# Expert weights read in 16 KB lines, with the rows gathered between gate and up and the final squares taken by block

## The chip, the cores and the metric

The kernel runs on one core of one Trainium2 chip. The metric is the device time of one execution in microseconds, as the median over runs of the same compiled program.

## The reference, cut to what matters

One decoder layer over 256 tokens of width 2048, all in float32. The change touches its second half: a norm, a router, and a mixture of 32 SwiGLU experts, two of them for each token.

```python
x = x + merged @ w_out[l]
h2 = rms_norm(x, norm2_w[l])
x = x + hierarchical_moe(h2, ...)          # router: top-1 group, top-2 expert inside it
return rms_norm(x, final_norm_w)
# one expert, on the rows xb of the tokens routed to it:
a = silu(xb @ w_gate[e]) * (xb @ w_up[e])  # w_gate, w_up: 2048 x 512
y = a @ w_down[e]                          # w_down: 512 x 2048
```

One expert has three matrices of 4 MiB, 12.58 MB together, and every expert is read once.

## The kernel before, in words

The first part is the dense half of the layer: `w_in`, state-space branch, attention, projections and `w_out`. It ends with a residual sum for every block of 512 columns n and every 128 tokens t (DVE, L1254), written in a permuted order into `h2p`; POOL copies it back into `x_t` (L813), TensorE turns it (L1741) and multiplies it by the router weights (L1752). A chain of small DVE operations then makes a table of items. An item is one expert with up to 32 of its tokens. The table here has one item more than there are experts, since one expert has more than 32 tokens.

The expert stage is a loop over these items on every engine. TensorE's order within an item: gate (L1816, two halves of 8 blocks), two transposes of the scatter weights (L1824), up (L1816, two halves), the gathering of the next item's rows by a selection matrix (`gather`, L1783), sums over the four row groups (L1832), turning the gathered rows (L1789), turning the activation (L1839), then `down(n)` for four blocks n (L1850), mixed with `scatter(n)` (L1864 and L1865), whose results DVE adds to `x_t` (L1428). A matmul here takes one block of 128 rows of a weight matrix. ScalarE copies the gate product out of PSUM, then the gathered rows (L748), takes the sigmoid (L750), and rounds the down products (L754).

Weights come through six slots of 2 MiB, `EXP_SLOT`: gate in slots 3 and 0, up in 1 and 5, down in 4 and 2. In the profile slot 3 is named `s`, slots 4 and 5 `r`, slots 0 to 2 `ring`. So one expert fills all six, and a slot is filled for the next expert when TensorE has finished with it. SyncE issues the transfers in the order gate, gate, up, up, down, down (L453), and before each it waits for `item_chunk`, which TensorE counts up chunk by chunk: the first down chunk after `down(1)`, the second after `down(3)`. The queue is served in this order. An item that uses the same expert as the one before it loads nothing.

A chunk's line, which is the longest contiguous piece of one transfer, is 8 KB for gate and up (four rows of 512 numbers, two such pieces for each partition) and 4 KB for down (half a row, four pieces for each partition).

After the loop ScalarE squares both halves of `x_t` with a running sum (L758), DVE makes the factor (L1442 to L1445), multiplies (L1450), and SyncE stores.

Of the kernel before, what the change touches and what calls it, by code (L numbers as in the profile page):

```python
# [9 lines left out]
ALU = mybir.AluOpType  # L10
# [4 lines left out]
P = 128  # L15
D = 2048
# [62 lines left out]
def hybrid_block(nc, a, out):  # L79
    ctx = ExitStack()  # L80
    with ctx:
# [24 lines left out]
        par = sb("par", [P, 1056])  # L106
# [57 lines left out]
        w1c, w2c = pv(16), pv(16)  # L164
        ss = pv(8)
        lamv = pv(8)
        assert o[0] <= 1056
# [68 lines left out]
        def raw_half(hc):  # L236
# [9 lines left out]
        h2p = h_t.rearrange("p t (n j d) -> p t n j d", n=4, j=4)  # L246
        h2T = [(sml, ypk)[n // 2][:, (n % 2) * W:(n % 2 + 1) * W].rearrange("p (k t) -> p k t", k=4) for n in range(4)]
# [42 lines left out]
            "gb_in hi_ok lo_ok half_used alo_ok si_ok istep sc_ps sc_free item_chunk moe_ok fss_done "  # L290
# [17 lines left out]
        A_JOBS = 7  # L308
        N_UT, N_A = 2 + 4, 2 + 4 + 7 * NQ
# [59 lines left out]
        def _(sp):  # L369
            sp.dma_start(ang[0:KT, 0:P], a["norm1_w"][0].rearrange("(k p) -> k p", k=KT)).then_inc(S["w1_in"], 16)  # L370
# [3 lines left out]
            for p in range(N_PIECE):  # L374
# [9 lines left out]
                if p == RAW + 9:  # L384
                    for n in range(4):
                        for name, dst in (("group", rwv[:, 4 * n:4 * n + 4, 0:NG]), ("expert", rwv[:, 4 * n:4 * n + 4, NG:NG + NE])):
                            sp.dma_start(dst, a[f"router_{name}_w"][0, n * BLK:(n + 1) * BLK].rearrange("(p j) e -> p j e", j=4)
                                         ).then_inc(S["rw_in"], 16)
# [52 lines left out]
            def expert_chunks(e):  # L441
                for name in ("expert_w_gate", "expert_w_up"):
                    w = a[name][0, e].rearrange("e (n p j) f -> p (e n) (j f)", n=4, j=4)
                    for c in range(2):
                        yield w[:, 2 * c:2 * c + 2, :], "k"
                w = a["expert_w_down"][0, e].rearrange("e (k p) n -> p (e k) n", k=FK)
                for c in range(2):
                    yield w[:, :, c * W:(c + 1) * W], "d"

            def fill(c, src, kind):  # L450
                s_ = EXP_SLOT[c]
                dst = slot(s_).rearrange("p (k n) -> p k n", k=2 if kind == "k" else FK)
                sp.dma_start(dst, src).then_inc(full[s_], 16)  # L453
# [29 lines left out]
        def _(act):  # L483
# [4 lines left out]
            act.dma_start(w2c.rearrange("p (n j) -> p n j", n=4), a["norm2_w"][0].rearrange("(n p j) -> p n j", n=4, j=4)).then_inc(S["w2_in"], 16)  # L488
# [234 lines left out]
            for n in range(4):  # L723
                for t in range(TT):
# [4 lines left out]
                    act.activation(bcw[:, m % 4 * BLK:(m % 4 + 1) * BLK], h2[:, t, n * BLK:(n + 1) * BLK], ACT.Square,  # L729
# [34 lines left out]
        def _(pool):  # L764
# [55 lines left out]
        def _(v):  # L820
# [11 lines left out]
            v.tensor_copy(w1c, pb[6][:, 0:KT]).then_inc(S["w1_ok"], 1)  # L832
# [404 lines left out]
            def h2T_out(n):  # L1237
                for i in range(2):
                    bank = v_bank()
                    v.tensor_tensor(h2T[n][:, 2 * i:2 * i + 2], bank[:].rearrange("p (k t) -> p k t", k=2),  # L1240
                                    bc(w2c[:, 4 * n + 2 * i:4 * n + 2 * i + 2], 2, T), ALU.mult).then_inc(S["v_free"], 1)
# [3 lines left out]
            for n in range(4):  # L1245
# [651 lines left out]
```

## Time and profile before

| | |
|---|---|
| median of 3 runs | 1692.6 us (1690.71 to 1694.11) |
| the profiled execution: its own time, and its span | 1691.4 us, 1689.7 us |
| expert stage, from the first gate product to the last scatter | 709.4 to 1676.7 us |
| busy share: TensorE, VectorE, ScalarE, GpSimd | 82%, 54%, 33%, 3% |
| granted TensorE clock, mean of the span | 0.94 |
| HBM read | 515.4 MB |

The span is the time from the first to the last instruction; what the execution's own time has beyond it (1.7 us) lies around the program. The first 40% of the span is the dense half. From there on the DMA row of the profile is full.

### The profile page before, as it was taken

How to read it: one execution, taken by the hardware profiler on the slowest of the kernel's cores; microseconds unless marked ns; L12 is line 12 of the kernel's file. 1: busy time of each engine (PE TensorE's matmuls, PEld its weight loads, DVE VectorE, ACT ScalarE, POOL GpSimd, SP SyncE). 2: the span in 40 equal slices, each digit the busy share in tenths (PEclk: the TensorE clock that was granted, in tenths of full speed). 3: DMA queues.
4: the chain of work that ended last, by engine and by line, in shares of the span. 5: the costliest groups of instructions: out<-in, count | busy, mean ns of one | idle time of the engine just before them, and what ended most of it. 6: DMA issues, size and time to landing. Idle time of an engine off the chain costs nothing.

```text
span 1689.7 us, 23428 instructions
## 1 busy us (share of the span) xinstructions
PE 1388.2 (82%) x8519; PEld 783.8 (46%) x8520; DVE 911.2 (54%) x1782; ACT 559.4 (33%) x788; POOL 43.4 (3%) x62
## 2 busy tenths in 40 slices
PE   6999999999989999787767777677778777677674
PEld 5788887777877888422222222222222222222221
DVE  3799787377656654444443534435354435345353
ACT  5554454456544333122222212122222222122222
POOL 5000000000000001000000000000000000000000
PEclk9999999999999999799998989989999989989997
DMA  8743665645554655699999999999969999999995
GB/s 235 164 150 100 191 195 169 189 149 151 173 200 155 244 199 207 246 420 416 418 418 416 419 416 419 418 417 419 416 265 418 419 416 419 417 418 419 416 419 216
DMA packets 143325, 522.61 MB, mean 309 GB/s; under 512 B 20256, under 2 KB 24672, under 8 KB 110128
## 3 DMA queue, kind: packets, MB, share of 16 engines
q1 hardware_dynamic: 141200, 519.11, 80.2%
q0 software_dynamic: 1264, 1.83, 0.4%
q10 hardware_dynamic: 816, 1.06, 0.2%
q8 instruction: 29, 0.48, 0.1%
q14 instruction: 16, 0.13, 0.0%
HBM read 515.41 MB, written 2.10 MB: 306 GB/s over the span
## 4 chain that ended last, share of the span: by engine, by line
PE 45%; DMA 42%; DVE 5%; ACT 4%; issue 2%; SPq 1%; DVEq 0%; POOL 0%; ACTq 0%
DMA r<-in_expert_w_up 40%; PE pb L1520 17%; PE pb L1667 11%; PE pb L1816 7%; PE pb L1850 2%; DMA ring<-in_expert_w_up 2%; PE pb L1783 1%; PE pb L1864 1%; DVE ring_r L857 1%; PE pb L1555 1%; PE pb L1564 1%; SPq L453 1%; ACT ring_r L497 1%; ACT r L629 1%; PE pb L1865 1%
## 5 line engine op out<-in xcount | busy, mean ns | idle before, releaser
L1520 PE MATMUL pb<-ring_r,ht_r 128*128 128x512 f32 x1024 | 327.6, 401 | 5.8 <-DVE ring_r L857 4.5
L1520 PEld LDWEIGHTS pb<-ring_r,ht_r 128*128 128x128 f32 x1024 | 192.1, 192 | 48.7 <-issue 7.7
L857 DVE TENSOR_TENSOR ring_r<-ring,ring_r 128x1024 fp32r<-128x1024 f32 x128 | 155.4, 1223 | 62.9 <-ACT ring_r L497 59.4
L497 ACT ACTIVATE ring_r<-ring 128x1024 fp32r<-128x1024 f32 x128 | 134.6, 1058 | 162.9 <-PE pb L1520 137.3
L1428 DVE TENSOR_TENSOR xa<-xa,pb 128x512 f32<-128x512 f32 x264 | 169.1, 681 | 9.5 <-PE pb L1865 9.1
L1864 PE MATMUL pb<-z_r,ht_r 128*128 128x512 f32 x264 | 125.1, 474 | 43.8 <-PE pb L1850 20.9
L754 ACT ACTIVATE z_r<-pb 128x512 fp32r<-128x512 f32 x132 | 78.8, 597 | 244.3 <-PE pb L1850 244.3
L1421 DVE TENSOR_TENSOR ypk_r<-pb,z_r 128x512 fp32r<-128x512 f32 x132 | 91.3, 692 | 123.6 <-ACT z_r L754 123.6
L1816 PE MATMUL pb<-r,ht 128*32 128x512 f32 x528 | 89.3, 809 | 72.9 <-DMA r<-in_expert_w_up 72.9
L1816 PE MATMUL pb<-ring,ht 128*32 128x512 f32 x1056 | 127.6, 600 | 8.1 <-DMA ring<-in_expert_w_up 8.1
L1864 PEld LDWEIGHTS pb<-z_r,ht_r 128*128 128x128 f32 x264 | 51.7, 196 | 175.6 <-DVE xa L1428 109.7
L1409 DVE COPY z<-pb 128x512 f32<-128x512 f32 x33 | 22.8, 692 | 203.8 <-PEq L1820 203.8
L748 ACT ACTIVATE z<-pb 128x512 f32<-128x512 f32 x33 | 19.7, 597 | 299.1 <-PE pb L1783 299.1
L1865 PE MATMUL pb<-ypk_r,ht_r 128*128 128x512 f32 x264 | 105.8, 401 | 0.0
L1520 PE MATMUL pb<-ring_r,bcw_r 128*128 128x512 f32 x256 | 103.3, 404 | 0.0
L646 ACT ACTIVATE r_r<-ring 128x2048 fp32r<-128x2048 f32 x35 | 66.9, 1916 | 109.2 <-DMA ring<-in_w_out 46.7
L1520 PE MATMUL pb<-ring_r 128*128 128x512 f32 x256 | 100.4, 392 | 0.0
L1850 PE MATMUL pb<-r,z 128*32 128x512 f32 x528 | 86.7, 788 | 15.4 <-DVE z L1417 15.4
L1171 DVE TENSOR_TENSOR ring_r<-ring,r_r 128x2048 fp32r<-128x2048 f32 x35 | 79.8, 2309 | 24.8 <-ACT r_r L646 24.4
L1667 PE MATMUL pb<-r_r,z_r 128*128 128x512 f32 x224 | 88.2, 394 | 0.0
L1783 PE MATMUL pb<-z,ht 128*32 128x512 f32 x544 | 74.6, 671 | 14.9 <-PE pb L1816 10.2
L1816 PE MATMUL pb<-s,ht 128*32 128x512 f32 x528 | 65.2, 612 | 24.3 <-issue 23.0
(346 smaller groups left out, 1836.6 us busy)
## 6 DMA issues: line engine op xcount, KB each, us to landing
ring<-in_w_in SPq DMA_DIRECT2D x128, 512.0 KB, 3.7
s<-in_expert_w_gate SPq DMA_DIRECT2D x32, 2048.0 KB, 21.5
ring<-in_expert_w_gate SPq DMA_DIRECT2D x32, 2048.0 KB, 23.3
ring<-in_expert_w_up SPq DMA_DIRECT2D x32, 2048.0 KB, 25.9
r<-in_expert_w_up SPq DMA_DIRECT2D x32, 2048.0 KB, 26.7
r<-in_expert_w_down SPq DMA_DIRECT2D x32, 2048.0 KB, 22.8
ring<-in_expert_w_down SPq DMA_DIRECT2D x32, 2048.0 KB, 22.5
ring<-in_w_out SPq DMA_DIRECT2D x8, 2048.0 KB, 7.9
```

Source lines behind the costliest of these rows:

```text
L497: act.activation(ring_r[:, hi_piece(p)], ring[:, raw_piece(p)], ACT.Copy).then_inc(S["whi_ok"], 1)
L857: v.tensor_tensor(ring_r[:, raw_piece(p)], ring[:, raw_piece(p)], ring_r[:, hi_piece(p)].bitcast(F32), ALU.subtract).then_inc(S["wlo_ok"], 1)
L1171: v.tensor_tensor(raw_half(hc)[1], raw_half(hc)[0], r45_r[:, hi_slot(hc)].bitcast(F32), ALU.subtract).then_inc(S["lo_ok"], 1)
L1421: v.tensor_tensor(ys_lo[:, n], pb[5 + n % 2][:], ys_hi[:, n].bitcast(F32), ALU.subtract).then_inc(S["dn_lo"], 1)
L1428: v.tensor_tensor(xs, xs, pb[(7, 1)[m % 2]][:], ALU.add).then_inc(S["sc_free"], 1)
L1520: ins = pe.matmul(pb[b0 + t][:], x_, w_[:, kk, :], start=(kt == 0 and j == 0), stop=(kt == KT - 1 and j == 2))
L1667: ins = pe.matmul(pb[b0 + t][:], x_, w_[:, kk, :], start=(first and kk == 0 and j == 0), stop=(last and kk == HK - 1 and j == 2))
L1783: ins = pe.matmul(pb[0][32 * n:32 * n + 32, :], sel[:, t], h2b[n][:, t].rearrange("p j d -> p (j d)"), start=(t == 0), stop=(t == TT - 1))
L1816: ins = pe.matmul(pb[2 + part][32 * g_:32 * g_ + 32, :], xT[:, kt % 4, kt // 4, :], wv[:, kk, :], start=(kt < 4), stop=(kt >= KT - 4))
L1850: ins = pe.matmul(pb[5 + n % 2][32 * k:32 * k + 32, :], aTe[:, k, :], wv[:, k, (n % 2) * BLK:(n % 2 + 1) * BLK], start=True, stop=True)
L1864: pe.matmul(bank, swt[:, t * P:(t + 1) * P], ys_hi[:, n], start=True, stop=False)
L1865: pe.matmul(bank, swt[:, t * P:(t + 1) * P], ys_lo[:, n], start=False, stop=True).then_inc(S["sc_ps"], 1)
```

## The change

1. Gate and up: a transfer now takes for each partition one contiguous piece of eight rows (16 KB); partition p holds the rows 16p to 16p+15 of the matrix. Down: partition p holds the rows 4p to 4p+3, and a transfer takes two of them (16 KB). Each transfer is still 2 MiB; the partition's pieces lie 32 KB apart in memory.
2. The column order of the rows follows: the residual sum (L1254 before) is written in place and in order into `x_t`, and POOL makes the permuted copy `h2m`, which the gathering reads; the first gathering therefore waits for POOL (`acc_ok`). The gate and up products are copied out of PSUM with a step of four. The norm's weights are loaded once more, as rows, at the program's head, and the router weights in two transfers of short lines in place of eight.
3. Down: `down(n)` needs rows of both slots for every n, so `down(0)` waits for both transfers, and both slots are given back after `down(3)`.
4. The gathering of the next rows stands between gate and up.
5. A sigmoid of one column at the head of each item loads the function table there.
6. The final squares go by block of 512 columns, each waiting only for its own block; DVE adds up the eight sums.

```diff
@@ expert_chunks and fill (SyncE)
-                    w = a[name][0, e].rearrange("e (n p j) f -> p (e n) (j f)", n=4, j=4)
+                    w = a[name][0, e].rearrange("e (p c m) f -> p (e c) (m f)", c=2, m=CH)
                     for c in range(2):
-                        yield w[:, 2 * c:2 * c + 2, :], "k"
-                w = a["expert_w_down"][0, e].rearrange("e (k p) n -> p (e k) n", k=FK)
+                        yield w[:, c:c + 1, :], "g"
+                w = a["expert_w_down"][0, e].rearrange("e (p k) n -> p (e k) n", k=FK)
                 for c in range(2):
-                    yield w[:, :, c * W:(c + 1) * W], "d"
+                    yield w[:, 2 * c:2 * c + 2, :], "k"
...
@@ head of the program and router weights (SyncE)
-            sp.dma_start(ang[0:KT, 0:P], a["norm1_w"][0].rearrange("(k p) -> k p", k=KT)).then_inc(S["w1_in"], 16)
+            for n in range(2):
+                sp.dma_start(ang[n * KT:(n + 1) * KT, 0:P], a[f"norm{n + 1}_w"][0].rearrange("(k p) -> k p", k=KT)).then_inc(S["w1_in"], 16)
...
+                    for name, dst in (("group", rwv[:, :, 0:NG]), ("expert", rwv[:, :, NG:NG + NE])):
+                        sp.dma_start(dst, a[f"router_{name}_w"][0].rearrange("(k p) e -> p k e", k=KT)).then_inc(S["rw_in"], 16)
...
@@ ScalarE
             with act.Fori(0, n_items) as i:
+                act.activation(ang[:, 16:17], ident[:, 0:1], ACT.Sigmoid)
                 act.wait_ge(S["gate_ps"], i + 1)
-                act.activation(gu[:, 0], pb[2][:], ACT.Copy).then_inc(S["gate_sb"], 1)
+                act.activation(gu[:, 0].rearrange("p (k j) -> p k j", k=FK), pb[2][:].rearrange("p (j k) -> p k j", k=FK), ACT.Copy).then_inc(S["gate_sb"], 1)
...
-            act.wait_ge(S["moe_ok"], 1)
-            for t in range(TT):
-                act.activation(h2[:, t, :], x_t[:, t, :], ACT.Square, accum_out=ss[:, t:t + 1]).then_inc(S["fss_done"], 1)
+            for n in range(4):
+                act.wait_ge(S["sc_free"], n_items * 8 + 2 * n + 1)
+                for t in range(TT):
+                    cols = slice(n * BLK, (n + 1) * BLK)
+                    act.activation(h2[:, t, cols], x_t[:, t, cols], ACT.Square, accum_out=sq8[:, t, n:n + 1]).then_inc(S["fss_done"], 1)
...
@@ GpSimd and VectorE, residual sum
-                    pool.tensor_copy(x_t[:, t, n * BLK:(n + 1) * BLK].rearrange("p (d j) -> p j d", j=4), h2p[:, t, n]).then_inc(S["acc_ok"], 1)
+                    pool.tensor_copy(h2m[n][:, t], x_t[:, t, n * BLK:(n + 1) * BLK].rearrange("p (q m) -> p m q", m=KT)).then_inc(S["acc_ok"], 1)
...
-                    v.tensor_tensor(h2p[:, t, n].rearrange("p j d -> p d j"), x_t[:, t, cols].rearrange("p (d j) -> p d j", j=4),
-                                    pb[2 * (n % 2) + t][:].rearrange("p (d j) -> p d j", j=4), ALU.add).then_inc(S["out_free"], 1)
+                    v.tensor_tensor(x_t[:, t, cols], x_t[:, t, cols], pb[2 * (n % 2) + t][:], ALU.add).then_inc(S["out_free"], 1)
...
@@ VectorE, end
+            steps(v.tensor_reduce(ss[:, 0:2], sq8, AX.X, ALU.add))
...
@@ TensorE
             pe.wait_ge(S["sel_ok"], 1)
+            pe.wait_ge(S["acc_ok"], 8)
             gather()
...
                         ins.then_inc(S["swt_ps"], 1)
-                pe.wait_ge(S["sel_ok"], i + 2)
-                gather()
+                        pe.wait_ge(S["sel_ok"], i + 2)
+                        gather()
...
                 def down(n):
-                    if n % 2 == 0:
-                        s_ = EXP_SLOT[4 + n // 2]
-                        pe.wait_ge(full[s_], loads * 16 + 16 * FILLS[s_])
+                    if n == 0:
+                        for s_ in (EXP_SLOT[4], EXP_SLOT[5]):
+                            pe.wait_ge(full[s_], loads * 16 + 16 * FILLS[s_])
...
                     for k in range(FK):
+                        wv = slot(EXP_SLOT[4 + k // 2])[:, (k % 2) * D:(k % 2 + 1) * D]
                         ins = pe.matmul(pb[5 + n % 2][32 * k:32 * k + 32, :], aTe[:, k, :],
-                                        wv[:, k, (n % 2) * BLK:(n % 2 + 1) * BLK], start=True, stop=True)
+                                        wv[:, n * BLK:(n + 1) * BLK], start=True, stop=True)
                     ins.then_inc(S["dn_ps"], 1)
-                    if n % 2:
+                    if n == 3:
                         pe.wait_ge(S["dn_ps"], i * 4 + n + 1)
-                        pe.sem_inc(S["item_chunk"], 1)
+                        pe.sem_inc(S["item_chunk"], 2)
```

TensorE in one item of the loop before, from the second half of up to `down(0)` (`r` and `ring` are slots; the 32x512 product of `z` and `ht` is the gathering, the 32x128 one the sums):

```order
2292 L1816 MATMUL pb<-r,ht 32x512 [waits slot5_full]
2293 L1816 MATMUL pb<-r,ht 32x512 x7
2294 L1819 REGISTER_ALU
2295 L1826 REGISTER_ALU [waits item_chunk]
2296 L1783 MATMUL pb<-z,ht 32x512 [waits sel_ok]
2297 L1783 MATMUL pb<-z,ht 32x512 x7
2298 L1832 MATMUL pb<-z,wp 32x128 [waits up_sb,gate_sb]
2299 L1832 MATMUL pb<-z,wp 32x128 x7
2303 L1839 MATMUL pb<-ident,ht 128x128 [waits ag_ok]
2304 L1850 MATMUL pb<-r,z 32x512 [waits slot4_full,at_ok]
2305 L1850 MATMUL pb<-r,z 32x512 x7
```

The same engine in the changed loop, from the end of gate to `down(0)`:

```order
2287 L1828 MATMUL pb<-ident,ht 128x128 [waits item_chunk,swr_ok]
2288 L1828 MATMUL pb<-ident,ht 128x128
2290 L1786 MATMUL pb<-z,ht 32x512 [waits sel_ok]
2291 L1786 MATMUL pb<-z,ht 32x512 x7
2293 L1820 MATMUL pb<-ring,ht 32x512 [waits slot1_full]
2295 L1820 MATMUL pb<-r,ht 32x512 [waits slot5_full]
2296 L1820 MATMUL pb<-r,ht 32x512 x7
2298 L1836 MATMUL pb<-z,wp 32x128 [waits item_chunk,up_sb,gate_sb]
2303 L1843 MATMUL pb<-ident,ht 128x128 [waits ag_ok]
2304 L1854 MATMUL pb<-r,z 32x512 [waits slot2_full,slot4_full,at_ok]
2305 L1854 MATMUL pb<-r,z 32x512
2306 L1854 MATMUL pb<-ring,z 32x512 x2
```

The gathering has moved from behind up to ahead of it, and the first product of `down(0)` waits for slots 4 and 2, where it waited for slot 4 alone.

ScalarE in one item before, from the loop's head to the sigmoid:

```order
195 L743 ACT_TABLE_LOAD
196 L743 ACTIVATE z<-pb 128x512
198 L745 ACTIVATE ht<-pb 128x256
199 L748 ACTIVATE z<-pb 128x512
200 L750 ACT_TABLE_LOAD
201 L750 ACTIVATE z<-pb 128x128
```

And in the changed loop:

```order
194 L744 ACT_TABLE_LOAD
195 L744 ACTIVATE ang<-ident 128x1
197 L746 ACTIVATE z<-pb 128x512
199 L748 ACTIVATE ht<-pb 128x256
200 L751 ACTIVATE z<-pb 128x512
201 L753 ACTIVATE z<-pb 128x128
```

Of two table loads for each item one is left, and none stands between the copy of the gathered rows and the sigmoid.

## Rows read from the trace of the kernel before

**Rows 1.** The page's slices, 40 equal ones: DMA busy tenths and GB/s
```profile
DMA  8743665645554655699999999999969999999995
GB/s 235 164 150 100 191 195 169 189 149 151 173 200 155 244 199 207 246 420 416 418 418 416 419 416 419 418 417 419 416 265 418 419 416 419 417 418 419 416 419 216
```

**Rows 2.** The chain that ended last, expert stage: start, us, what
```profile
738.42 3.68 PE pb L1816 x32
...
764.47 3.68 PE pb L1816 x32
...
772.32 24.98 DMA r<-in_expert_w_up
...
1191.62 27.34 DMA r<-in_expert_w_up
```

**Rows 3.** Stages: length, busy time of five engines, granted clock, DMA share, GB/s
```profile
716.00:1218.00 502.00, 373.88 (x2589) 121.97 (x2585) 221.52 (x494) 116.39 (x190) 0.00 (x0) 0.92 1.02 418
1246.00:1660.00 414.00, 307.23 (x2134) 100.40 (x2129) 182.88 (x407) 95.06 (x154) 0.00 (x0) 0.92 1.02 418
1228.00:1243.00 15.00, 12.89 (x77) 4.24 (x70) 10.40 (x23) 3.74 (x6) 0.00 (x0) 0.90 0.05 10
```

**Rows 4.** The same view of two shorter stretches, one after the other
```profile
1128.00:1137.00 9.00, 6.52 (x52) 1.93 (x52) 0.97 (x2) 2.16 (x3) 0.00 (x0) 0.81 1.03 412
1138.00:1156.00 18.00, 15.61 (x98) 5.18 (x98) 11.01 (x25) 4.63 (x8) 0.00 (x0) 0.91 1.01 422
```

**Rows 5.** Timeline of one item: start, us, engine, line, out<-in
```profile
1116.42 0.37 SPq L453 DMA_DIRECT2D ring<-in_expert_w_down  x1
...
1128.63 3.50 PE L1816 MATMUL pb<-r,ht 128*32 128x512 f32 x16 [2.38 <-DMA r<-in_expert_w_up]
...
1138.24 3.25 PE L1850 MATMUL pb<-r,z 128*32 128x512 f32 x16 [0.47 <-DVE z L1417]
```

**Rows 6.** Timeline around the item that loads nothing
```profile
1219.01 1.92 PE L1816 MATMUL pb<-r,ht 128*32 128x512 f32 x16 [3.05 <-DMA r<-in_expert_w_up]
...
1221.25 1.92 PE L1783 MATMUL pb<-z,ht 128*32 128x512 f32 x16 [0.31 <-PE pb L1816]
...
1223.91 1.28 ACT L750 ACT_TABLE_LOAD   x1
...
1227.03 3.30 PE L1850 MATMUL pb<-r,z 128*32 128x512 f32 x16 [0.47 <-DVE z L1417]
...
1239.13 1.92 PE L1816 MATMUL pb<-s,ht 128*32 128x512 f32 x16 [0.69 <-issue]
...
1241.26 0.39 SPq L453 DMA_DIRECT2D s<-in_expert_w_gate  x1
```

**Rows 7.** Timeline of the last item and the end
```profile
1655.04 3.64 PE L1816 MATMUL pb<-r,ht 128*32 128x512 f32 x16 [3.06 <-DMA r<-in_expert_w_up]
...
1665.72 1.92 PE L1850 MATMUL pb<-r,z 128*32 128x512 f32 x16 [0.47 <-DVE z L1417]
...
1674.54 0.20 ACT L755 ACTIVATE z<-ident 128x1 f32<-128x1 f32 x1
...
1678.65 1.89 ACT L758 ACTIVATE z<-xa 128x2048 f32<-128x2048 f32 x1
```

**Rows 8.** Timeline, end of the dense half and first gathering
```profile
662.60 0.62 ACT L729 ACTIVATE bcw<-z 128x512 f32<-128x512 f32 x1
...
683.90 2.01 DVE L1254 TENSOR_TENSOR z<-xa,pb 128x512 f32<-128x512 f32 x2 [16.94 <-PE pb L1667]
...
685.04 2.11 POOL L813 COPY xa<-z 128x512 f32<-128x512 f32 x2 [22.32 <-DVE z L1254]
...
702.64 3.64 PE L1783 MATMUL pb<-z,ht 128*32 128x512 f32 x16 [4.63 <-DVE ht L1364]
```

**Rows 9.** The page's costliest groups: the sum that writes in place
```profile
L1428 DVE TENSOR_TENSOR xa<-xa,pb 128x512 f32<-128x512 f32 x264 | 169.1, 681 | 9.5 <-PE pb L1865 9.1
```

**Rows 10.** Timeline, head of the program
```profile
0.79 0.41 SPq L370 DMA_DIRECT2D ang<-in_norm_w  x1
```

More of the change, by code:

```diff
@@ L105, in hybrid_block @@
         sml = sb("sml", [P, 2048])
-        par = sb("par", [P, 1056])
+        par = sb("par", [P, 1072])
         bcw = sb("bcw", [P, 2048])
@@ L163, in hybrid_block @@
         a8 = pv(128)
-        w1c, w2c = pv(16), pv(16)
+        w12, w2c = pv(32), pv(16)
+        w1c, w2r = w12[:, 0:KT], w12[:, KT:2 * KT]
         ss = pv(8)
         lamv = pv(8)
-        assert o[0] <= 1056
+        assert o[0] <= 1072
         p32 = ypk[0:32, 1408:1792]
@@ L246, in hybrid_block @@
         h2p = h_t.rearrange("p t (n j d) -> p t n j d", n=4, j=4)
+        h2m = [h_t.rearrange("p t (m q) -> p t m q", m=KT)[:, :, :, 32 * n:32 * n + 32] for n in range(4)]
         h2T = [(sml, ypk)[n // 2][:, (n % 2) * W:(n % 2 + 1) * W].rearrange("p (k t) -> p k t", k=4) for n in range(4)]
@@ L308, in hybrid_block @@
         A_JOBS = 7
+        SC0 = 6
         N_UT, N_A = 2 + 4, 2 + 4 + 7 * NQ
@@ L384, in _ @@
                 if p == RAW + 9:
[L385 to L388, printed above, removed]
+                    for name, dst in (("group", rwv[:, :, 0:NG]), ("expert", rwv[:, :, NG:NG + NE])):
+                        sp.dma_start(dst, a[f"router_{name}_w"][0].rearrange("(k p) e -> p k e", k=KT)).then_inc(S["rw_in"], 16)
                 if p == 4 * PPC + RAW - 1:
@@ L442, in expert_chunks @@
                 for name in ("expert_w_gate", "expert_w_up"):
-                    w = a[name][0, e].rearrange("e (n p j) f -> p (e n) (j f)", n=4, j=4)
+                    w = a[name][0, e].rearrange("e (p c m) f -> p (e c) (m f)", c=2, m=CH)
                     for c in range(2):
-                        yield w[:, 2 * c:2 * c + 2, :], "k"
-                w = a["expert_w_down"][0, e].rearrange("e (k p) n -> p (e k) n", k=FK)
+                        yield w[:, c:c + 1, :], "g"
+                w = a["expert_w_down"][0, e].rearrange("e (p k) n -> p (e k) n", k=FK)
                 for c in range(2):
-                    yield w[:, :, c * W:(c + 1) * W], "d"
+                    yield w[:, 2 * c:2 * c + 2, :], "k"
             def fill(c, src, kind):
                 s_ = EXP_SLOT[c]
-                dst = slot(s_).rearrange("p (k n) -> p k n", k=2 if kind == "k" else FK)
+                dst = slot(s_).rearrange("p (k n) -> p k n", k=2 if kind == "k" else 1)
                 sp.dma_start(dst, src).then_inc(full[s_], 16)
@@ L831, in _ @@
             v.wait_ge(S["w1_ps"], 1)
-            v.tensor_copy(w1c, pb[6][:, 0:KT]).then_inc(S["w1_ok"], 1)
+            v.tensor_copy(w12, pb[6][:, 0:2 * KT]).then_inc(S["w1_ok"], 1)
             v.wait_ge(S["w1_ok"], 1)
@@ L1387, in _ @@
             v.sem_inc(S["up_sb"], 1)
-            v.sem_inc(S["sc_free"], 1)
+            v.sem_inc(S["sc_free"], 1 + SC0)
             v.wait_ge(S["acc_ok"], 8)
@@ L1392, in _ @@
                 v.wait_ge(S["swt_ps"], i + 1)
-                v.wait_ge(S["sc_free"], i * 8 + 1)
+                v.wait_ge(S["sc_free"], i * 8 + 1 + SC0)
                 for t in range(TT):
@@ L1437, in _ @@
                 accumulate(3)
-            v.wait_ge(S["sc_free"], n_items * 8 + 1)
-            v.sem_inc(S["moe_ok"], 1)
-            v.wait_ge(S["fss_done"], 2)
+            v.wait_ge(S["sc_free"], n_items * 8 + 1 + SC0)
+            v.wait_ge(S["fss_done"], 8)
+            steps(v.tensor_reduce(ss[:, 0:2], sq8, AX.X, ALU.add))
             steps(v.tensor_scalar(ss[:, 2:4], ss[:, 0:2], 1.0 / D, NORM_EPS, ALU.mult, ALU.add))
             v.sem_inc(S["froot_done"], 1)
-            v.wait_ge(S["fss_done"], 3)
+            v.wait_ge(S["fss_done"], 9)
             steps(v.reciprocal(ss[:, 6:8], ss[:, 4:6]))
@@ L1472, in _ @@
             pe.wait_ge(S["ident_ok"], 1)
-            pe.wait_ge(S["w1_in"], 16)
-            pe.transpose(pb[6][:, 0:KT], ang[0:KT, 0:P], ident[0:KT, 0:KT]).then_inc(S["w1_ps"], 1)
+            pe.wait_ge(S["w1_in"], 32)
+            pe.transpose(pb[6][:, 0:2 * KT], ang[0:2 * KT, 0:P], ident[0:2 * KT, 0:2 * KT]).then_inc(S["w1_ps"], 1)
             def x_turn(n):
@@ L1748, in logits @@
                 if n == 0:
-                    pe.wait_ge(S["rw_in"], 16 * 8)
+                    pe.wait_ge(S["rw_in"], 16 * 2)
                 for k in range(4):
@@ L1835, in _ @@
                 pe.wait_ge(S["xg_sb"], i + 2)
-                pe.wait_ge(S["sc_free"], i * 8 + 1)
+                pe.wait_ge(S["sc_free"], i * 8 + 1 + SC0)
                 gather_turn()
@@ L1861, in scatter @@
                         if m >= 2:
-                            pe.wait_ge(S["sc_free"], i * 8 + m)
+                            pe.wait_ge(S["sc_free"], i * 8 + m + SC0)
                         bank = pb[(7, 1)[m % 2]][:]
```

13 lines of the change are left out of this document (6 added, 7 removed).

## The prediction

> **What bounds the kernel now.** I read the page's slices first. From the eighteenth on, the DMA engines are full in every slice but one, at 416 to 420 GB/s, and in that one they move 265 [rows 1]. That is the expert stage, 57% of the span. So the first question is whether TensorE or the transfers set its pace. The chain that ended last answers it: after two items in which only TensorE's work stands (738.42 to 764.47, an item of 26.05 us) it becomes a row of waits for the second up chunk. The first of them ends at 772.32 + 24.98 = 797.30, the last before the break at 1191.62 + 27.34 = 1218.96, and there are 14 periods between them: 30.12 us for an expert [rows 2]. An expert is six transfers of 2.097 MB, 12.58 MB, and 12.58 MB in 30.12 us is 418 GB/s, which is what the stage view shows for 502 us and again for 414 us [rows 3]. TensorE alone would need 26.05 us, so about 4 us of each item are waits. Where PE shows 80% busy it is not the bound here: its waits move, the rate of the transfers does not.
>
> Two places are not bound in this way. Between 1228 and 1243 us almost nothing is transferred (10 GB/s) [rows 3]: all slots are full and waiting for TensorE, because the item that starts at 1239.13 uses weights that are already there, and the next slot comes free only after its first gate chunk, when SyncE issues at 1241.26 [rows 6]. And after the last transfer, TensorE's down products, the squares and the store are all that is left [rows 7].
>
> **The change, part by part.**
>
> *Longer lines.* The slots are served in the order gate, up, down, so a window of time can be given to one kind. While down chunks (4 KB lines) come in, the engines move 412 GB/s, while gate and up chunks (8 KB lines) come in, 422 [rows 4]. I take the second and get the first from the period, since a short window cuts lines at its edges: four chunks at 422 are 8.389 MB / 422 = 19.88 us, which leaves 10.24 us of 30.12 for the two down chunks, 409.6 GB/s. Over 16 engines an 8 KB line then costs 16 x 8192 B / 422 GB/s = 310.6 ns and a 4 KB line 160.0 ns. Two short lines cost 9.4 ns more than one long one, so 9.4 ns are paid for each line and the rest goes with the bytes. A 16 KB line by this is 2 x 310.6 - 9.4 = 611.8 ns, or 428.5 GB/s, and an expert 29.37 us. Saved: 0.75 us for each of the 31 experts that are loaded inside the stage (17 at full rate before the break, 14 after), **-23.4 us**. With 412 for down the cost of a line is 7.5 ns, the expert 29.46 us and the saving 20.5. No row shows a line of 16 KB. If nothing but bytes counted, an expert would take 12.58 MB / 435 GB/s = 28.9 us and 37 us would go; if it went no faster than 8 KB lines, 29.82 us and 9 us would go. I take the straight line through the two sizes that are measured.
>
> The Trainium skill (DMA: Bandwidth & Descriptors, Bandwidth) measures 425 GB/s for a 16 MB load; at that rate an expert would be 29.61 us and the sum 7.6 us less gain than mine. No run here shows that size yet.
>
> *Down waits for both chunks, and gives both slots back at the end.* Three things follow. (a) In the steady stretch: after the second down chunk has landed, the next expert's four gate and up chunks are in the queue, 4 x 4.9 = 19.6 us of transfers. `down(0)` to the release at `down(3)` took from about 1108.1 (one period of 30.12 ahead of 1138.24) to 1116.42, 8.3 us [rows 5]. So the two down transfers are issued 11 us ahead of the point at which the queue would run dry. And TensorE's chain needs 26 us for an item against 29.4: cost nothing. The cover is these 11 us; were they gone, every microsecond later would come 31 times. (b) At the break: before, `down(0)` began 8.02 us after the second up chunk's first product (1219.01 to 1227.03) [rows 6], without the second down chunk. Now it begins when that has landed, two chunks of 4.9 us after the up chunk, at 9.8 us. Everything up to the first gate product of the next item, and with it the next transfer, is **1.8 us** later. (c) In the first item, which runs before the queue is filled, both down transfers are issued after `down(3)`, 4.9 us after the first was before; the four chunks ahead end at about 716 + 19.6 = 735.6 and the release comes at about 734.6 (3.8 us ahead of the next gate product at 738.42 [rows 2], as 1227.03 + 8.3 stands to 1239.13 [rows 6]), too short before it to have the next lines flowing: **+0.5 us**, between 0 and 1.
>
> *Gathering earlier, table earlier.* TensorE's gathering (1.92 us) [rows 6] no longer stands between up and the sums; of it 1.2 us were on the way, since the copy of up takes 0.7 meanwhile. The table load of 1.28 us [rows 6] goes from the same way, of which about 0.9 counted. Both shorten the way to `down(0)` by 2 us, and it then waits 2 to 4 us for the second down chunk, in every item and in the last one too. So they are worth **0**: what they save is given to a wait. They are the reserve that keeps (a) true. The copies out of PSUM with a step of four may take more than 0.6 us each (the strided sum below takes 1.0 for one in place of 0.68); they lie under the same wait.
>
> *The last item.* The second up chunk lands at 1655.04, `down(0)` starts at 1665.72, 10.68 later, as TensorE's clock was low in between (16 products in 3.64 us, against 1.92 for the same sixteen at the full clock) [rows 7]. Now it starts 9.8 later. But it comes out of a wait, and after one the pair `down(0)`, `down(1)` takes 3.25 us [rows 5] where it had 1.92 [rows 7]: -0.9 + 1.3 = **+0.4 us**.
>
> *Squares by block.* ScalarE is free from 1674.54 + 0.20. Eight squares of 512 columns at 0.61 each (the next one of this kind starts 0.62 after it [rows 8]) end at about 1679.8, against 1680.54 for the two long ones [rows 7]; the last block's own data come at 1676.7, before its turn. DVE's extra sum of eight columns costs some 0.3. **-0.4 us**. It looks like 2.6 us if only the last block counted, but the eight are bound by ScalarE itself.
>
> *Dense end.* Two residual sums took 2.01 us with the strided write; in place they are 0.68 each [rows 9], overlapped 1.3, and TensorE's turns wait for them at the last block [rows 8]. **-0.7 us**. The first gathering now waits for POOL, whose last two copies start at 685.04 and take 2.1; the gathering starts at 702.64 [rows 8], so 15 us cover it even at several times that duration: 0.
>
> *Head.* One more small transfer ahead of the x loads, at 0.41 us for the issue [rows 10]: **+0.4 us**. The router weights come in 4096 short lines in place of 1024, while dense work runs: the DMA row shows 3 to 8 tenths there [rows 1], and eight issues become two. 0, with 1 us either way.
>
> Sum: -23.4 + 1.8 + 0.5 + 0 + 0.4 - 0.4 - 0.7 + 0.4 = **-21.4 us**, from the profiled execution's 1691.4 to 1670.0. That execution is 1.2 us below the median of 1692.6, so for the median I say **1671.2 us**.
>
> **The rivals.**
>
> *The lines are cut.* If the hardware moved 16 KB lines as pieces of 8 KB, an expert would be 29.82 us: -9.3 in place of -23.4, time 1685. For it: no line over 8 KB is in any transfer here, so nothing shows that one is moved whole. Against it: 8 KB lines are moved faster than 4 KB ones, so there is no cut at 4 KB.
>
> *The pitch, slower than before.* The partitions' pieces now lie 32 KB apart, before 8 KB; engines that run in step could then ask the same part of memory. If that costs as much as the short lines did, and all six chunks go at 409.6 GB/s, an expert is 30.72 us, +18.6 in place of -23.4, time 1713. It decides from the point where an expert takes more than 30.12 - 2.0 / 31 = 30.06 us (the other terms are +2.0). For it: down was the slower kind, and its pieces too left gaps (4 KB of each 8). Against it: `w_in` has rows of 8192 numbers, so its lines lie 32 KB apart too, and the dense half has no bound of this kind. The Trainium skill (DMA: Bandwidth & Descriptors, Latency and other measured facts) has row pitches of large powers of two halving the rate, at 4 MiB, a fifth lost at 2 MiB and next to nothing at 512 KiB; 32 KB is far below that, so by that table the rate stays.
>
> *The queue runs dry.* If the late release cost all its 11 us of cover, the time would be TensorE's: an item of landing wait plus down (8.3) plus the rest. It would need the way through an item to grow from 26 us to over 29.4. The new order of the copies, the clock (0.92 on average in this stage [rows 3]) and the wait for both chunks all work on it. At 30 us an item: -3.7 + 2.0, time 1691, no difference.
>
> **How the numbers follow.** Forecast, straight line within 4 us: 60%. Cut at 8 KB, or a gain between that and the forecast, as by the skill's rate (1679 to 1686): 22%. Pitch: 10%. Dry queue: 4%. Still faster than the forecast, towards bytes alone (1657): 4%. The range 1664 to 1687 holds the first two and part of the last, some 83%. The measurement can tell 0.2%, 3.4 us, from no change: faster 0.87, same 0.03, slower 0.10.
>
> **What would show it.** GB/s in the slices of the stage at 427 to 430, and alike in windows of any kind: the first step. The chain's waits on the second down chunk in place of the second up one, 29.4 us apart: the second. Packets of 16 KB in the count, and the count about 40,000 lower for the stage (24,576 in place of 65,536 lines): whether lines are whole. A DMA gap at the break about 2 us longer. `down(0)` started by DMA. I am wrong if the rate stays at 422 or falls, or if slices within the stage show gaps.

## The result: faster by 1.24%, as forecast, and the profile after

| | before | changed |
|---|---|---|
| median of four runs each, same chip | 1691.65 us (1690.58 to 1694.11) | 1671.32 us (1669.77 to 1672.89) |
| profiled execution: own time, span | 1691.4, 1689.7 us | 1672.07, 1670.3 us |
| mean granted clock | 0.94 | 0.921 |

The ratio is 0.9876, with a 95% interval of 0.9864 to 0.9888. The forecast was 1671.2.

The page of the changed kernel has the slices and the packet count:

```profile
DMA  8743665655654656599999999999959999999994
GB/s 235 161 158 99 183 191 169 187 163 143 198 177 176 223 180 252 206 389 428 431 428 428 428 430 428 428 427 431 428 244 429 427 428 431 428 428 429 430 427 208
DMA packets 101917, 522.61 MB, mean 313 GB/s; under 512 B 19792, under 2 KB 24224, under 8 KB 76912
```

Where [rows 1] had 416 to 420 GB/s, there are 427 to 431. The DMA engines were as full before, so this is not a gap closed: the same bytes take less engine time. The page of before counts 143,325 packets; there are 41,408 fewer now.

The stage and four short stretches in the windows view (length; busy time of TensorE, its weight loads, VectorE, ScalarE, GpSimd; granted clock, DMA share, GB/s):

```profile
770.00:1190.00 420.00, 308.52 (x2159) 106.05 (x2155) 183.64 (x411) 80.35 (x156) 0.00 (x0) 0.87 1.01 429
1110.00:1119.00 9.00, 7.70 (x62) 2.58 (x66) 5.41 (x16) 1.81 (x6) 0.00 (x0) 1.00 1.02 433
1120.00:1128.00 8.00, 3.53 (x41) 1.35 (x33) 2.12 (x5) 0.28 (x1) 0.00 (x0) 0.83 1.01 430
1128.00:1137.00 9.00, 7.73 (x40) 2.26 (x40) 4.18 (x7) 1.85 (x4) 0.00 (x0) 0.77 1.01 431
1218.00:1233.00 15.00, 13.36 (x80) 4.29 (x72) 10.39 (x23) 3.88 (x6) 0.00 (x0) 0.90 0.08 16
```

The stretch from 1120 us lies mostly in down chunks (the second of them lands at 1129.01), the two of 9 us mostly in up and in gate chunks. They differ by 3 GB/s and down is not the slowest, where [rows 4] have down 10 below the rest. The last row is the break: still almost nothing is moved.

The chain that ended last (start, us, what), from one landing of the second down chunk to the next, and then the first and the last of its DMA rows at full rate before the break:

```profile
784.91 20.88 DMA ring<-in_expert_w_down
...
1108.50 0.33 SPq L455
1108.94 20.07 DMA ring<-in_expert_w_down
1129.14 3.37 PE pb L1854 x16
...
1137.03 0.33 SPq L455
1137.47 20.92 DMA ring<-in_expert_w_down
1158.53 3.64 PE pb L1854 x16
...
1197.27 19.84 DMA ring<-in_expert_w_down
```

The first ends at 805.79, the last at 1217.11: 14 periods of 29.38 us, where [rows 2] give 30.12. The chain now waits for the second down chunk and passes through down and its release. The waits of TensorE in the same stretch (us in total, times, longest) say it again:

```profile
PE pb L1854 <- DMA ring<-in_expert_w_down: 59.9, 14, 4.9
```

In the timeline the break and the last item look so:

```profile
1217.24 1.07 PE L1854 MATMUL pb<-r,z 128*32 128x512 f32 x2 [3.88 <-DMA ring<-in_expert_w_down]
...
1229.33 1.92 PE L1820 MATMUL pb<-s,ht 128*32 128x512 f32 x16 [0.75 <-issue]
...
1231.45 0.34 SPq L455 DMA_DIRECT2D s<-in_expert_w_gate  x1
...
1645.24 1.07 PE L1854 MATMUL pb<-r,z 128*32 128x512 f32 x2 [4.50 <-DMA ring<-in_expert_w_down]
...
1656.85 1.29 DVE L1432 TENSOR_TENSOR xa<-xa,pb 128x512 f32<-128x512 f32 x2 [0.23 <-PE pb L1869]
...
1660.41 0.61 ACT L763 ACTIVATE z<-xa 128x512 f32<-128x512 f32 x1
...
1662.11 4.87 DVE L1453 SCALAR_TENSOR_TENSOR xa<-xa,par,bcw 128x1024 f32<-128x1024 f32 x4
```

From the last landing before the break (1217.11) to the next transfer it is 14.3 us. Before, the second down chunk landed, by the forecast's 10.24 us for two down chunks, at 1218.96 + 10.24 = 1229.20, and the next transfer was issued at 1241.26 [rows 6], 12.1 later: the break is 2.3 us longer.

### The profile page after: what moved, and what is told of

Its sections match the earlier page's. It is cut to its first block, busy times and chain, and to the rows that moved or that the text cites. A ratio compares the mean times of both kernels' runs of the same rounds, so it can differ in the third digit from the quotient of the medians.

```text
span 1670.3 us, 23344 instructions
## 1 busy us (share of the span) xinstructions
PE 1379.6 (83%) x8519; PEld 792.3 (47%) x8520; DVE 908.9 (54%) x1783; ACT 524.9 (31%) x800; POOL 43.4 (3%) x62
## 4 chain that ended last, share of the span: by engine, by line
PE 51%; DMA 36%; DVE 6%; ACT 3%; issue 2%; SPq 1%; PEldq 0%; POOL 0%; DVEq 0%; ACTq 0%
DMA ring<-in_expert_w_down 35%; PE pb L1523 16%; PE pb L1670 11%; PE pb L1854 11%; PE pb L1868 3%; PE pb L1869 2%; PE pb L1820 2%; DVE ring_r L862 1%; PE pb L1558 1%; PE pb L1786 1%; ACT ring_r L499 1%; ACT r L631 1%; PE pb L1567 1%; SPq L455 1%; PE pb L1655 0%
## 5 line engine op out<-in xcount | busy, mean ns | idle before, releaser
L1854 PE MATMUL pb<-r,z 128*32 128x512 f32 x528 | 182.8, 805 | 126.4 <-DMA ring<-in_expert_w_down 124.5
L1854 PE MATMUL pb<-ring,z 128*32 128x512 f32 x528 | 182.7, 807 | 0.0
L1868 PE MATMUL pb<-z_r,ht_r 128*128 128x512 f32 x264 | 130.3, 494 | 29.8 <-DVE xa L1432 17.9
L1854 PEld LDWEIGHTS pb<-r,z 128*32 128x32 f32 x528 | 30.0, 131 | 197.1 <-issue 184.5
L1869 PE MATMUL pb<-ypk_r,ht_r 128*128 128x512 f32 x264 | 109.6, 415 | 0.0
## 6 DMA issues: line engine op xcount, KB each, us to landing
ring<-in_expert_w_down SPq DMA_DIRECT2D x32, 2048.0 KB, 20.3
```

Of the source, the lines that this page charges most:

```text
L1854: ins = pe.matmul(pb[5 + n % 2][32 * k:32 * k + 32, :], aTe[:, k, :], wv[:, n * BLK:(n + 1) * BLK], start=True, stop=True)
L1868: pe.matmul(bank, swt[:, t * P:(t + 1) * P], ys_hi[:, n], start=True, stop=False)
L1869: pe.matmul(bank, swt[:, t * P:(t + 1) * P], ys_lo[:, n], start=False, stop=True).then_inc(S["sc_ps"], 1)
```

## The experiments

Each kernel was timed beside the kernel before on the same chip. Ratios are to that kernel, whose medians were 1690.83 us in the first set, 1691.24 in the second, 1692.44 in the third.

### The size of a line: `lines8` and `lines4`

The changed kernel, with the same slots, the same order of work and 2 MiB transfers, but pieces of 8 KB (two for each partition) or 4 KB (four).

```diff
-                    w = a[name][0, e].rearrange("e (p c m) f -> p (e c) (m f)", c=2, m=CH)
+                    w = a[name][0, e].rearrange("e (p j c m) f -> p (e j) c (m f)", j=2, c=2, m=4)
...
-                w = a["expert_w_down"][0, e].rearrange("e (p k) n -> p (e k) n", k=FK)
+                w = a["expert_w_down"][0, e].rearrange("e (p j c) n -> p (e j) c n", j=2, c=2)
...
-                            kt = c * CH + kk
+                            kt = 8 * (kk // 4) + 4 * c + kk % 4
...
```

`lines4` has `j=4, c=2, m=2` in the first line, and takes half a row at a time for down, as before.

> The changed kernel, but each transfer takes two 8 KB lines for each partition in place of one of 16 KB; order of work, slots and pieces' overall place in memory as in the changed kernel. Theory (each line costs 9.4 ns beside its bytes): 422 GB/s in the expert stage, 29.82 us for an expert, 31 x 0.45 = 14 us more than the changed kernel, 1685. Rival (the gain comes from the new order of work, not from the lines): 1671 to 1673, and 428 GB/s.

> The changed kernel with four 4 KB lines for each partition and transfer. Theory of the cost for each line: 409.6 GB/s, 30.72 us for an expert, 31 x 1.35 = 42 us more than the changed kernel, 1713, slower than the kernel before. If the rate goes with the kind of matrix and not with the line, gate and up stay at 422 and the time is about 1690.

`lines8`: 1685.43 us (1684.42 to 1685.97), ratio 0.996 (0.9945 to 0.9975). `lines4`: 1719.01 us (1716.41 to 1719.56), ratio 1.0155 (1.0139 to 1.017). The windows of the stage, `lines8` first:

```profile
770.00:1190.00 420.00, 305.02 (x2139) 103.81 (x2135) 183.58 (x411) 80.24 (x155) 0.00 (x0) 0.88 1.01 422
```

```profile
770.00:1190.00 420.00, 350.31 (x2098) 118.40 (x2097) 177.46 (x399) 77.93 (x151) 0.00 (x0) 0.90 1.03 410
716.00:732.00 16.00, 13.88 (x100) 4.13 (x96) 2.55 (x6) 1.84 (x5) 0.00 (x0) 0.93 0.81 317
```

And the landings in the chain, `lines8` and then `lines4`:

```profile
785.07 21.20 DMA ring<-in_expert_w_down
...
1203.47 20.28 DMA ring<-in_expert_w_down
```

```profile
854.13 21.03 DMA ring<-in_expert_w_down
...
1192.05 21.03 DMA ring<-in_expert_w_down
```

14 periods of 29.82 us and 11 of 30.72: both to the hundredth what was forecast from the trace of before, where only a mixture of the two sizes was to be seen. So with 8 KB lines the change keeps 5.4 of its 20.3 us: 31 x 0.30 = 9.3 come from down's longer lines, and everything else in it costs about 4. The step to 16 KB brings the other 14.9, of which 31 x 0.44 = 13.6 are the rate. The page of `lines8` counts 126,493 packets, 24,576 more than the changed kernel, which is the number of 16 KB pieces in 32 experts; each had become two. So a 16 KB piece is one packet in the count and costs less than two of 8 KB, and the first rival is out.

`lines4` is 6 us above its 1713. Three places of its trace have them: the queue starts slower (the second row above, 317 GB/s), the break is 16.8 us from landing to issue where the changed kernel has 14.3, and its first gate product comes 1.3 later. The first two come mostly from TensorE and not from the transfers. With pieces of two rows, a chunk holds blocks for only two of the four row groups, `pb[2 + part][32 * g_:...]`, so its products run two at a time and not four. The 32 products of gate in the second item, `lines4` first and then the changed kernel:

```profile
742.45 5.41 PE pb L1820 x32
```

```profile
737.69 3.68 PE pb L1820 x32
```

That makes TensorE's part of an item 3.4 us longer (27.4 us from this gate product to the next item's, 24.0 in the changed kernel), which counts while the queue fills; of the 2.5 us more at the break, 1.7 lie in the first gate chunk and 0.8 in the products ahead of it. The steady stretch is not touched by it: TensorE still waits there for the second down chunk, in 12 items of 14.

### The pitch: `pitch16`

Each chunk takes 128 neighbouring lines of 16 KB, so that the partitions' pieces lie 16 KB apart and not 32. The norm's weights, the permuted copy and the copies out of PSUM follow this order.

```diff
-                    w = a[name][0, e].rearrange("e (p c m) f -> p (e c) (m f)", c=2, m=CH)
+                    w = a[name][0, e].rearrange("e (c p m) f -> p (e c) (m f)", c=2, m=CH)
-                w = a["expert_w_down"][0, e].rearrange("e (p k) n -> p (e k) n", k=FK)
+                w = a["expert_w_down"][0, e].rearrange("e (c p k) n -> p (e c) (k n)", c=2, k=2)
```

> The changed kernel with lines of 16 KB, but the partitions' lines lie 16 KB apart, so that each transfer reads one contiguous 2 MiB block; the column order follows. If the distance of 32 KB costs nothing: 428 GB/s, 29.37 us for an expert, 1671 (1669 to 1673). If it costs something the expert comes closer to 29.0 us and the time to 1660.

1673.03 us (1671.12 to 1674.2), ratio 0.9885 (0.987 to 0.99).

```profile
770.00:1190.00 420.00, 306.86 (x2147) 105.74 (x2147) 183.63 (x411) 80.29 (x155) 0.00 (x0) 0.87 1.01 428
```

The period is 29.37 us. A pitch of 32 KB costs nothing that can be measured beside one of 16 KB. The Trainium skill (DMA: Bandwidth & Descriptors, Latency and other measured facts) has copies between tensors in memory lose a fifth of the rate at a row pitch of 2 MiB and half of it at 4 MiB. No run here goes there.

### Down's double wait alone: `before_both`

The kernel before, where only `down(0)` waits for both transfers and both slots are given back after `down(3)`.

```diff
-                    if n % 2 == 0:
-                        s_ = EXP_SLOT[4 + n // 2]
-                        pe.wait_ge(full[s_], loads * 16 + 16 * FILLS[s_])
+                    if n == 0:
+                        for s_ in (EXP_SLOT[4], EXP_SLOT[5]):
+                            pe.wait_ge(full[s_], loads * 16 + 16 * FILLS[s_])
...
-                    if n % 2:
+                    if n == 3:
...
-                        pe.sem_inc(S["item_chunk"], 1)
+                        pe.sem_inc(S["item_chunk"], 2)
```

> The kernel before with one edit: the first down product waits for both down transfers, and both slots are given back after the last one. Theory: the rate and the period of 30.12 us stay; 2.3 us more at the break, 0.8 in the first item, 1 in the last: 4 us more than before, 1695.8 (1694 to 1697). Rival (late slots let the queue run dry): gaps in every expert, period over 30.2, time over 1697.

1698.32 us (1695.88 to 1699.55), ratio 1.0035 (1.0022 to 1.0047): 7.5 us lost, where 4 were expected. In the steady stretch nothing is lost: the stage has the same 418 GB/s, and the chain about the same 30.1 us between landings.

```profile
770.00:1190.00 420.00, 306.19 (x2106) 102.12 (x2098) 181.57 (x406) 95.08 (x154) 0.00 (x0) 0.90 1.02 418
```

Its chain, two of the landings:

```profile
1118.62 21.46 DMA ring<-in_expert_w_down
...
1148.92 21.29 DMA ring<-in_expert_w_down
```

The timeline of the break shows what is lost once:

```profile
1230.52 3.64 PE L1850 MATMUL pb<-r,z 128*32 128x512 f32 x16 [2.70 <-DMA ring<-in_expert_w_down]
...
1245.46 0.39 SPq L453 DMA_DIRECT2D s<-in_expert_w_gate  x1
```

From the landing (0.14 ahead of 1230.52) to the issue it is 15.1 us, 3.0 more than before: 2.3 for the later start of `down(0)`, and 0.7 because from there to the next gate product it is 12.8 us where it was 12.1, with the pair in 3.64 us and not 3.30. The span grew by 7.3 us. Of these 1.1 are a later first gate product (710.57), in a stretch that the edit does not touch, and 1.3 the last item: its `down(0)` starts 10.23 us after the last up chunk's first product and not 10.68, but 25.7 us ahead of the end and not 24.0. What is left, 1.9, lies nearly whole behind the break: from the first transfer there to the last up chunk's first product it is 415.6 us (1245.46 to 1661.06), before 413.8 (1241.26 to 1655.04). The forecast has no term for this place, and which part of the filling takes it stays open. The first filling, which had one, lost nothing (509.7 us from the first gate product to the last up product ahead of the break, before 509.6), in part by chance: the clock rose sooner there (1.00 in the window 716 to 732 us, before 0.89). So the double wait costs where the queue has to be started or is run out, and in the old order of work it costs more than the 2.7 (+1.8, +0.5, +0.4) of the forecast.

### The small parts taken back: `small_back`

The changed kernel with the gathering behind up again, without the early sigmoid, and with two long squares.

```diff
-                act.activation(ang[:, 16:17], ident[:, 0:1], ACT.Sigmoid)
...
-                        pe.wait_ge(S["sel_ok"], i + 2)
-                        gather()
...
+                pe.wait_ge(S["sel_ok"], i + 2)
+                gather()
...
```

> The changed kernel with three edits taken back: the gathering again behind up, no sigmoid at the item's head (so a second table load in each item), and the final squares as two long ones. Theory (hidden under down's wait for its second transfer): the period stays 29.37 us, the waits for that transfer fall from 4.8 us to about 3; only the first item (1 to 2 us later) and the squares (0.4) count: 1671 to 1674. Rival (they are part of the gain): at 2 us an item, 33 times, the time comes near the kernel before.

1674.2 us (1672.7 to 1675.18), ratio 0.9901 (0.9888 to 0.9915). The period is 29.37 us; the two waits of TensorE in 760 to 1180 us share what was one:

```profile
PE pb L1850 <- DMA ring<-in_expert_w_down: 31.4, 14, 2.3
...
PE pb L1816 <- DMA r<-in_expert_w_up: 16.2, 14, 2.5
```

So the earlier gathering and table are worth nothing in the steady stretch, as forecast: of 4.3 us of wait for an item (59.9 / 14) 2.2 stay in the same place. They are not worth nothing in all. From the first gate product to the first landing of the chain it is 98.3 us here (708.34 to 806.63) and 96.1 in the changed kernel (709.72 to 805.79), because while the queue fills, TensorE's chain sets the time (the second item takes 24.0 us in the changed kernel and 25.7 here, from one issue of the first gate chunk to the next). And from the last addition's end to the final multiplication it is 4.7 us here, 4.0 there. By the medians the three parts together bring 2.9 us, by the two ratios 4.2, at the edge of what the intervals tell.

### A later release: `late_release`

Both down slots are given back after all scatter products, not after `down(3)`.

```diff
-                    if n == 3:
-                        pe.wait_ge(S["dn_ps"], i * 4 + n + 1)
-                        pe.sem_inc(S["item_chunk"], 2)
...
+                pe.wait_ge(S["sc_ps"], i * 8 + 9)
+                pe.sem_inc(S["item_chunk"], 2)
```

> The changed kernel, but both down slots are given back after the last scatter, 3.8 us later. Theory (11 us of cover in the steady stretch): the period stays 29.37 us; 3 to 4 us more in the first item, and some 2 where transfers begin again after the item that loads nothing, since there the release comes just as the queue runs dry: 1676 to 1678. Rival (no cover): 3.8 us in every item, 1790.

1674.72 us (1672.76 to 1678.97), ratio 0.9907 (0.9886 to 0.9928), a little less than the 1676 to 1678 expected. The period is 29.39 us, the same within 0.01. The loss is in the two stretches in which the queue has just been started, and in the break between them, which is 15.7 us long and not 14.3 (the next gate product now stands behind the wait for the scatters). The two stretches are in the windows view:

```profile
732.00:744.00 12.00, 9.24 (x70) 3.17 (x70) 7.15 (x19) 3.34 (x7) 0.00 (x0) 1.00 0.73 291
...
1252.00:1262.00 10.00, 7.38 (x54) 2.48 (x56) 6.44 (x18) 2.72 (x6) 0.00 (x0) 1.00 0.89 356
```

The changed kernel's first row is this:

```profile
732.00:744.00 12.00, 10.18 (x73) 3.40 (x75) 8.25 (x20) 3.21 (x8) 0.00 (x0) 1.00 0.98 399
```

At 428 GB/s, 12 us at 291 are 3.8 us lost, at 399 they are 0.8. The down transfers were issued 2.2 us later (735.91 against 733.69). Behind the break the changed kernel has 439 GB/s from 1252 to 1262 us. So the third rival, the dry queue, exists in two places and not in the steady stretch, where the release comes some 3 us later (11.7 us after the landing and not 8.6) and costs nothing.

### Longer still: `wide_down` and `wide_both`

In the changed kernel the two down slots lie side by side and down is one transfer of 4 MiB, with lines of 32 KB. `wide_both` does the same with up; gate stays as it is, since its slots are not neighbours.

```diff
-        EXP_SLOT = (3, 0, 1, 5, 4, 2)
+        EXP_SLOT = (3, 0, 1, 2, 4, 5)
...
-                w = a["expert_w_down"][0, e].rearrange("e (p k) n -> p (e k) n", k=FK)
-                for c in range(2):
-                    yield w[:, 2 * c:2 * c + 2, :], "k"
+                yield a["expert_w_down"][0, e].rearrange("e (p k) n -> p e (k n)", k=FK), (4, 2)
...
+                    if name == "expert_w_up":
+                        yield a[name][0, e].rearrange("e (p m) f -> p e (m f)", m=KT), (2, 2)
```

(The last two lines are `wide_both` alone.)

> The changed kernel with up in slots 1 and 2, down in 4 and 5, and the two down transfers made one of 4 MiB with 32 KB lines. Nothing is waited for later, as down waits for both anyway. By 9.4 ns for each line the two chunks take 9.71 us in place of 9.79, 2.3 us less in all: 1669. If the straight line ends at 16 KB: 1671 or more.

> As the kernel with one down transfer, and the two up transfers also made one with 32 KB lines; up then waits for all of it. By 9.4 ns for each line: period 29.22 us, 31 x 0.15 = 4.7 us less than the changed kernel, 1666.6. Against it: the first up product starts later, which may come to bear in the first items.

`wide_down`: 1667.87 us (1667.43 to 1672.0), ratio 0.9862 (0.9847 to 0.9877). `wide_both`: 1665.76 us (1664.61 to 1666.73), ratio 0.9851 (0.9835 to 0.9868). The stage and the chain of `wide_both`:

```profile
770.00:1190.00 420.00, 313.54 (x2163) 105.97 (x2163) 185.84 (x415) 81.44 (x157) 0.00 (x0) 0.90 1.00 430
```

```profile
783.16 21.14 DMA r<-in_expert_w_down
...
1192.76 20.50 DMA r<-in_expert_w_down
```

14 periods of 29.21 us; in `wide_down` they are 29.30. `wide_both` is the fastest version measured, 25.5 us below the kernel before on its chip. All periods together:

| lines of gate, up, down | by 9.4 ns a line | measured |
|---|---|---|
| 4 KB | 30.72 us | 30.72 us |
| 8, 8, 4 KB (before) | | 30.12 us |
| 8 KB | 29.82 us | 29.82 us |
| 16 KB | 29.37 us | 29.38 us |
| 16, 16, 32 KB | 29.30 us | 29.30 us |
| 16, 32, 32 KB | 29.22 us | 29.21 us |

The sums in the last two rows halve the lines of a third and of two thirds of 29.37 us: an expert has 768 lines of 16 KB, 48 on each of 16 engines, so 8 lines fewer at 9.4 ns are 0.075 us for each third. These two kernels also have one and two transfers fewer for each expert, and no run parts that from the longer lines.

### The head: `head_short` and `head_long`

The load of the second norm's weights as a column differs between the kernels: pieces of 64 B in the changed one, 16 B before. Each kernel was given the other's pieces (the edit shown is that of `head_short`; `head_long` is its reverse); the rows are then scaled by weights in the wrong order, which leaves all work as it is.

```diff
-            act.dma_start(w2c, a["norm2_w"][0].rearrange("(p m) -> p m", m=KT)).then_inc(S["w2_in"], 16)
+            act.dma_start(w2c.rearrange("p (n j) -> p n j", n=4), a["norm2_w"][0].rearrange("(n p j) -> p n j", n=4, j=4)).then_inc(S["w2_in"], 16)
```

> The changed kernel, but the column copy of the second norm's weights is read as before, in pieces of 16 bytes (512 of them) in place of 64 bytes (128). The weights then stand in the order of before beside rows in the new order, so the rows given to the experts are scaled by the wrong weights. Theory (the short pieces hold up the x loads at the program's head): x is turned at 8.6 us as before, and the first dense product is at 15.0. Rival (it is something else in the head): 7.9 to 8.3 as in all other kernels with the new head.

> The kernel before with that one load taken in pieces of 64 bytes (the order of the weights is then wrong for the experts' rows here too). Theory: x is turned about half a microsecond or more earlier, at 8.1 or less, as the small transfer ahead of x that the changed kernel has is not there. Rival: 8.4 to 8.7 as before.

`head_short` (the changed kernel with short pieces): 1672.15 us of two runs, ratio 0.9878 (0.985 to 0.9907). `head_long` (the kernel before with long ones): 1691.71 us, ratio 1.0003 (0.999 to 1.0015). The start of the chain in the kernel before, and then in the changed one:

```profile
1.25 7.38 DMA xa<-in_x
8.62 0.04 issue
8.67 1.13 PE pb L1484 x4
```

```profile
1.25 0.41 SPq L374
1.66 0.05 issue
1.71 6.37 DMA xa<-in_x
8.08 0.04 issue
8.13 1.13 PE pb L1487 x4
```

Issued 0.46 us later, x lands 0.55 earlier. With the pieces exchanged, TensorE began to turn x at 7.96 and at 8.38 us: each stayed with its own kernel's side, so the pieces are not the cause. What else in the head makes x land sooner stays open.

## Why the prediction was right, and where its steps missed

The sum was right to 0.1 us of the median, and some of that is luck: the break and the last item were priced too low, the head had the wrong sign, and the gain of the earlier gathering was missed. Point by point, on the profiled spans (1689.7 to 1670.3, -19.4; the forecast was -21.4):

- **Longer lines, -23.4.** Right, with 31 x 0.74 = 22.9 us measured. The fixed cost of 9.4 ns for each line, taken from a mixture of two sizes, held from 4 to 16 KB, and the periods with 32 KB lines fit it too. By the Trainium skill's 425 GB/s for a large load (DMA: Bandwidth & Descriptors, Bandwidth) the sum would have been, as an estimate, some 7.5 us less gain (the forecast wrote 7.6). The trace has 429, and the measurement decides.
- **The break, +1.8.** Mis-sized: 14.3 us against 12.1, +2.3. From `down(0)` to the next gate product it is 12.1 us in both (1217.24 to 1229.33, and 1227.03 to 1239.13 [rows 6]), so all of it is the later start of `down(0)`: before, it began 2.2 us ahead of the second down chunk's landing, now 0.1 behind it. The step that failed is 9.8 - 8.02. The 9.8 are two down chunks at the new rate, and their saving of 0.44 is already in the 31 periods; counted once it is 10.24 - 8.02 = 2.2. That the changed kernel's clock costs nothing more here is not the rule: in other profiles with this order of work the same 12.1 us are up to 13.0 (`lines8`), with more products in the low clock.
- **First item, +0.5.** From the first gate product to the last landing ahead of the break it is 507.4 us (709.72 to 1217.11), before 519.8 (709.44 to 1229.20), 12.4 less, of which 17 x 0.74 = 12.6 are the rate: +0.2 is left, and +0.1 by the same sum behind the break. But this is a balance: `small_back`, without the earlier gathering and table, is 2.2 us longer in the first filling, so without them the term would have been some 2.4.
- **Gathering and table, 0.** Right in the steady stretch and missed outside it: those 2.2 us are theirs, where the text had seen only the wait that takes all. So this error and that of the first item's term set each other off, which is luck. How large each is stays uncertain, since `before_both`, where the clock rose sooner, loses nothing in the first filling.
- **Last item, +0.4.** Too low on both sides. The start was to bring -0.9 and brought -0.4: `down(0)` begins 0.1 us behind the second down chunk's landing, before 0.5 behind it (1654.99 + 10.24 to 1665.72), and again the forecast counted the 0.44 of the faster pair twice. The clock costs +2.0 and not +1.3: from `down(0)` to the last addition it is 11.6 us against 9.65, 1.7 of it in the first sixteen products (3.64 us against 1.92).
- **Squares, -0.4.** The right sign, but too small: the final multiplication comes 3.97 us after the last addition's end, where it came 4.72 after, -0.75. ScalarE's eight squares run without a pause, as said.
- **Dense end, -0.7.** The last pair of residual sums takes 1.37 us, not 2.01: -0.64. Its effect on the total can't be seen: the first gate product comes at 709.72 (709.44 before), and in the ten other profiles of this study between 708.3 and 712.4 with nothing changed on the way that would explain it.
- **Head, +0.4.** The sign was wrong. The first dense product starts at 14.54 us, before at 15.08. The step that failed is that one transfer more ahead of the x loads makes them land later.

The stage was to bring -22.0 and brought -20.8 (first gate product to last `down(0)`, 956.3 to 935.5), which is -22.9 + 2.3 + 0.2 + 0.1 - 0.4 within 0.1; the end +0.9 and it was +1.1; up to the first gate product -0.3 and it was +0.3. The forecast was for 1670.0 against 1691.4 and the profiled execution had 1672.07; the median was nearer because the executions scatter by 3 us.

Of the rivals, cut lines fall with `lines8`. The pitch falls with `pitch16`, for 32 against 16 KB. The dry queue is confined by `late_release` to the two places where the queue is started, and no run took more than 3 of the 11 us of cover away.

## What to carry to other kernels

Where the DMA row is full and TensorE's waits move about without changing the period, the stage's rate is set inside the transfers; divide it by the kind of transfer in short windows, take two line sizes, and the straight line through them gave the worth of a third here. A wait that is doubled or a release that is put off costs nothing while the queue holds more than it, but price it apart at each place where the queue is filled anew. Take both ends of such a price at one rate, or the saving of the faster transfers is counted twice. And count the products behind a long wait at the low clock where TensorE's chain is the path.

## What the runs showed of the hardware that was not expected

The cost of a line, 9.4 ns of its engine's time, held from 4 to 16 KB, and the periods with 32 KB lines fit it, though fewer transfers may have part in them. The rest of a line's time goes with its bytes: 310.6 - 9.4 = 301.2 ns for 8 KB, which over 16 engines is 435 GB/s. Lines of 16 KB are counted as one packet. The granted clock of the stage fell from 0.92 to 0.87 although the kernel became faster: the 4 to 5 us that TensorE waits now lie in one piece (in `small_back`, where they lie in two, it is 0.91), and the sixteen products behind them take up to 3.64 us, at 1.2 GHz, where they take 1.92 at 2.4. In the steady stretch this is hidden under the transfers. And x landed earlier in the head of each kernel with the new order of small loads (TensorE begins at 7.9 to 8.3 us) than in those with the old (8.4 to 8.7), for a reason that two runs did not find.
